# The end of each expert pass: when the last gated pair is turned, and what ScalarE and VectorE do before the next input

### What does this kernel compute?

```python
def moe_swiglu(h, w_r, b_r, wg, wu, wd):
    logits = (h @ w_r + b_r).astype(F32)
    probs = jax.nn.softmax(logits, axis=-1)
    top_v, top_i = lax.top_k(probs, TOP_K)          # TOP_K = 2, N_EXPERTS = 8
    top_v = top_v / jnp.sum(top_v, axis=-1, keepdims=True)
    combine = jnp.sum(jax.nn.one_hot(top_i, N_EXPERTS, dtype=F32) * top_v[..., None], axis=-2)
    y = jnp.zeros_like(h)
    for e in range(N_EXPERTS):                       # inner width D_FF_EXPERT = 1408
        y = y + combine[..., e:e + 1] * swiglu(h, wg[e], wu[e], wd[e])
    return y
```

### What does the change do?

On TensorE the last pair is turned ahead of the next gather. On ScalarE and VectorE the last down tile and the last pair are split ahead of the next pass's first gate/up tile; that tile's first half stays ahead of the take of the next input, and its second half comes after it.

```diff
@@ TensorE, end of a pass @@
                     down(ET - 3)
+                    turn_hidden(PAIRS - 1)
                     pe.wait_ge(from_slot_ready, i + 2)
                     pe.wait_ge(x_added, i * 4 + 6)
                     gather(i + 2)
-                    turn_hidden(PAIRS - 1)
                     down(ET - 2)
                     down(ET - 1)
@@ ScalarE @@
-                def gate_up_leading(i, t):
+                def gate_up_leading(i, t, halves=(0, 1)):
                     act.wait_ge(sem_exp[t], i * 16 + 16)
-                    for a in range(2):
+                    for a in halves:
...
                     leading(ET - 2)
-                    gate_up_leading(i + 1, 0)
                     leading(ET - 1)
+                    hidden_leading(PAIRS - 1)
+                    gate_up_leading(i + 1, 0, (0,))
                     take_input(i + 2)
-                    hidden_leading(PAIRS - 1)
+                    gate_up_leading(i + 1, 0, (1,))
                     gate_up_leading(i + 1, 1)
@@ VectorE @@
-                def gate_up_rest(i, t):
-                    for a in range(2):
+                def gate_up_rest(i, t, halves=(0, 1)):
+                    for a in halves:
...
                     rest(ET - 2)
-                    gate_up_rest(i + 1, 0)
                     rest(ET - 1)
+                    hidden_rest(PAIRS - 1)
+                    gate_up_rest(i + 1, 0, (0,))
                     take_input(i + 2)
-                    hidden_rest(PAIRS - 1)
+                    gate_up_rest(i + 1, 0, (1,))
                     gate_up_rest(i + 1, 1)
```

### What did one profiled run look like?

One profiled execution on the slowest core, in us unless ns is written; L12 is line 12 of the kernel. 1 busy time (PEld: TensorE's weight loads), 2 busy tenths in 40 slices (PEclk: granted clock), 3 DMA queues, 4 the chain that ended last, 5 costly groups with the idle time before them and its releaser, 6 DMA issues.

```text
span 1454.4 us, 20738 instructions
## 1 busy us (share of the span) xinstructions
PE 1396.8 (96%) x7822; PEld 1148.8 (79%) x7822; DVE 982.6 (68%) x1474; ACT 632.5 (43%) x997; POOL 186.6 (13%) x136
## 2 busy tenths in 40 slices
PE   6999999989999999999999999899999999999996
PEld 4787788658788888888879887687888888888885
DVE  3756876764634443444378786646898898898896
ACT  3443334642310110100036434645676776676674
POOL 0049970000000000000005940000000000000000
PEclk9999999989999999999999999989999999999998
DMA  9344443412422322323234213159977978977940
GB/s 397 133 174 173 174 174 117 174 59 99 155 94 87 113 91 87 108 81 109 97 113 174 88 59 131 44 220 407 351 296 307 350 297 305 353 292 309 355 170 29
DMA packets 30882, 267.08 MB, mean 184 GB/s; under 512 B 3424, under 2 KB 3552, under 8 KB 4960
## 3 DMA queue, kind: packets, MB, share of 16 engines
q1 hardware_dynamic: 30816, 266.16, 48.5%
HBM read 265.09 MB, written 1.05 MB: 183 GB/s over the span
## 4 chain that ended last, share of the span: by engine, by line
PE 83%; DVE 7%; ACT 4%; issue 3%; DMA 3%; SPq 0%; DVEq 0%; ACTq 0%
PE ps L535 38%; PE ps L991 17%; PE ps L1011 7%; PE ps L854 4%; PE ps L557 3%; PE ps L718 2%; DMA sb_arena<-mod 2%; PE ps L542 2%; PE ps L683 1%; PE ps L754 1%; PE ps L773 1%; DMA sb_arena<-in 1%; DVE sb_egu_lo L2009 1%; DVE sb_ew_lo L2020 1%; PE ps L582 1%
## 5 line engine op out<-in xcount | busy, mean ns | idle before, releaser
L535 PE MATMUL ps<-sb_h_hi,sb_w_hi 128*128 128x512 f32 (+1 forms) x640 | 241.8, 378 | 1.5 <-DVE sb_w_lo L1542 1.1
L535 PE MATMUL ps<-sb_h_hi,sb_w_lo 128*128 128x512 f32 (+1 forms) x640 | 239.5, 374 | 0.0
L535 PE MATMUL ps<-sb_h_lo,sb_w_hi 128*128 128x512 f32 (+1 forms) x640 | 239.4, 374 | 0.0
L991 PE MATMUL ps<-sb_egu_lo,sb_h_lo 128*128 128x512 f32 (+1 forms) x384 | 144.7, 377 | 0.0
L535 PEld LDWEIGHTS ps<-sb_h_hi,sb_w_hi 128*128 128x128 f32 x640 | 121.1, 189 | 27.2 <-DVE sb_w_lo L1542 2.0
L535 PEld LDWEIGHTS ps<-sb_h_hi,sb_w_lo 128*128 128x128 f32 x640 | 121.0, 189 | 21.6
L535 PEld LDWEIGHTS ps<-sb_h_lo,sb_w_hi 128*128 128x128 f32 x640 | 121.1, 189 | 20.6
L1541 DVE CAST sb_w_hi<-sb_arena 128x2048 fp32r<-128x2048 f32 (+1 forms) x38 | 45.5, 1196 | 129.2 <-PE ps L535 116.6
L2009 DVE TENSOR_TENSOR sb_egu_lo<-sb_arena,sb_con_r 128x1024 fp32r<-128x1024 f32 x98 | 115.3, 1218 | 15.2 <-ACT sb_con_r L1362 15.1
L2020 DVE TENSOR_TENSOR sb_ew_lo<-sb_arena,sb_ew_hi 128x1024 fp32r<-128x1024 f32 x88 | 107.2, 1218 | 11.6 <-ACT sb_ew_hi L1375 11.6
L2155 POOL TENSOR_SCALAR sb_arena<-sb_arena,sb_small 128x512 f32<-128x512 f32 (+1 forms) x60 | 106.2, 1770 | 5.9
(11 more groups left out here) (325 smaller groups left out, 3043.4 us busy)
## 6 DMA issues: line engine op xcount, KB each, us to landing
sb_arena<-experts SPq DMA_DIRECT2D x90, 1536.0 KB, 8.7
sb_arena<-mod SPq DMA_DIRECT2D x48, 1024.0 KB, 5.2
sb_arena<-in SPq DMA_DIRECT2D x24, 1024.0 KB, 5.6
sb_arena<-gate SPq DMA_DIRECT2D x11, 1024.0 KB, 4.8
sb_arena<-up SPq DMA_DIRECT2D x11, 1024.0 KB, 4.7
sb_arena<-out SPq DMA_DIRECT2D x8, 1024.0 KB, 5.7
sb_arena<-down SPq DMA_DIRECT2D x8, 1024.0 KB, 4.8
sb_arena<-down SPq DMA_DIRECT2D x4, 768.0 KB, 4.2
```

Of the source, the lines that this page charges most:

```text
L535: ins = pe.matmul(o, left[a], right[b], start=(k == first and n == 0), stop=(k == final and n == len(PRODUCTS) - 1))
L991: ins = pe.matmul(o, x[:, k, :], w[:, span, :], start=(k == 0 and n == 0), stop=(k == KD - 1 and n == 2))
```

### How long did it take before?

| | before |
|---|---|
| median of three runs | 1454.64 us |
| profiled execution, span | 1454.4 us |
| TensorE (PE) busy | 1396.8 us, 96% |
| VectorE (DVE) busy | 982.6 us, 68% |
| ScalarE (ACT) busy | 632.5 us, 43% |
| from 996.4 to 1436.0 us (8 passes): PE / DVE / ACT busy | 431.59 / 390.69 / 317.01 us |

### Faster or slower?

Slower: a run takes 0.65% more time than it did.

The changed kernel takes 1465.47 us (median of six runs, 1461.49 to 1469.64); beside them the kernel before has 1455.10 us (1453.73 to 1459.92). The ratio is 1.0065, with a 95% interval of 1.0051 to 1.0079: slower by over half a per cent.

What follows compares the result with a forecast made beforehand. The prediction took ScalarE's unbroken chain after the gather, passed on through VectorE to a full TensorE, to bound the passes; seven boundaries at 0.85 us added 6.0 us, giving 1460.0 us, range 1452.5 to 1463.0.

Steps and rivals of the forecast that it cites:

- mechanism for the passes: At pass boundaries, a further half tile (about 1.0 us) behind the input take delays ScalarE, then VectorE, then TensorE.
- That the removed wait would bring nothing: Ahead of the last down product TensorE's 0.84 us wait goes, but the gain is spent ahead of the gated product.
- The size per pass: At each of seven boundaries between passes, TensorE comes about 0.85 us later and the delay stays: 6.0 us.
- ScalarE's 0.95 us more: After the input take, a half of about 1.0 us replaces a 0.15 us copy; the turn delays the gather 0.1 us.
- how close TensorE already was to VectorE: At the gated product after the third tile, TensorE already waited 0.15 us for VectorE, so VectorE's delay passes on.
- The last pass: At its end the take of the output waits for ScalarE instead of the down product; nothing is gained.
- The total: Whole kernel: 1460.0 us, range 1452.5 to 1463.0; chances 0.04 faster by over 0.5%, 0.76 within, 0.20 slower.

### Why the prediction missed its range, though its mechanism for the passes held

**The main cause.** The change puts the second half of the next pass's first gate/up tile (1.06 us on ScalarE) behind the take of the next input. ScalarE then works without a pause up to the leading part of the third tile, which VectorE and TensorE wait for. TensorE's idle time ahead of the third tile's products became 1.50 us, for 0.84 us taken away elsewhere, and a pass (one expert, from gather to gather) grew from 54.51 to 55.38 us. Moving only that half in the kernel before gave passes of 55.43 us and 1463.08 us beside 1455.87; leaving the tile whole in the changed kernel gave 54.43 us and 1453.95 us, and leaving the half where the change puts it but making one of ScalarE's two down tiles only behind the third tile gave 54.42 us and 1455.17 us. That settles the cause of the longer pass from both sides.

**That the removed wait would bring nothing: right.** The forecast was that the 0.84 us gained ahead of the last down product are spent before the third tile. With the last pair turned ahead of the gather and the first tile left whole, 0.51 us reappeared ahead of the third tile and 0.23 us more ahead of the first turn (TensorE's transpose of a gated pair). Only with one of ScalarE's down tiles taken out of the chain as well did the kernel gain, from 1454.66 to 1448.39 us, while taking out that down tile alone left it at 1455.00 us.

**The size per pass: right.** 0.85 us was forecast and 0.88 us came, 6.1 us over seven passes where 6.0 us was said. The step was read from two distances: ScalarE's 0.95 us more, which came as 0.92 us (0.81 us between the take and the second tile, and 0.11 us by the later gather), and how close TensorE already was to VectorE (a wait of 0.15 us ahead of the first turn).

The Trainium skill, page "ScalarE: Activation LUTs", section "What ACT_TABLE_LOAD costs", gives 186 ns plus 0.833 ns an element for an activation with immediate scale and bias, and an overlap of about 93 ns with the next one. Worked out for 1024 elements that is an estimate of 1.04 us, of which an estimated 0.95 us count in a row. The trace agrees: 1.06 us for the half tile, and 0.95 us from its start to the next one's (1049.87 to 1050.82).

**The last pass: wrong, the step that failed.** The forecast put what comes after the last boundary at nothing: the take of the output would wait for ScalarE instead of for the down product. From the start of the last gather to the end of the span it took 27.36 us before and 28.00 us after, 0.64 us more. It waited for VectorE. In the last pass VectorE also splits the output. Between the take of the input and that output it had, before, the last pair's short rest and the second tile of a further pass; after the change it has the second half of the first tile there too. The forecast had looked at ScalarE alone there. Timeline of the end, first the kernel before, then the changed one:

```profile
1434.95 1.27 ACT L1355 ACTIVATE sb_h_lo<-ps,sb_tiny 128x512 fp32r<-128x512 f32 x2 [0.98 <-PE ps L1011]
1435.67 0.75 DVE L1992 SCALAR_TENSOR_TENSOR sb_small_r<-ps,sb_tiny,sb_h_lo 128x512 fp32r<-128x512 f32 x1 [0.27 <-ACT sb_h_lo L1355]
```

```profile
1439.79 2.35 DVE L2010 TENSOR_TENSOR sb_egu_lo<-sb_arena,sb_x_r 128x1024 fp32r<-128x1024 f32 x2
1440.39 1.26 ACT L1355 ACTIVATE sb_h_lo<-ps,sb_tiny 128x512 fp32r<-128x512 f32 x2
1442.06 0.75 DVE L1993 SCALAR_TENSOR_TENSOR sb_small_r<-ps,sb_tiny,sb_h_lo 128x512 fp32r<-128x512 f32 x1
```

Counted from the last gather (1427.04 and 1432.80 us), ScalarE starts the output after 7.91 us before and 7.59 us now, and VectorE after 8.63 us before and 9.26 us now, when its weight tile is done. With the pair ahead but the tile whole this end took 26.98 us (1425.62 to 1452.6), so here too it is the half tile that costs. A further 0.11 us is the turn that stands ahead of the first gather in the loop (56.28 us instead of 56.17 between the first two gathers).

**The total: too low, and the range with it.** The forecast added 7 x 0.85 = 6.0 us to 1454.64 us, which makes 1460.6 us, and said 1460.0, up to 1463.0; it put 0.76 on a result within half a per cent and 0.20 on a slower one, which came. Passes, first gather and end make 6.1 + 0.11 + 0.64 = 6.9 us, about 1461.5 us from that same median: inside the range. The timed runs gave 1465.47 us beside 1455.10, and on another occasion 1464.17 us beside 1455.87. So the 0.64 and 0.11 us that the forecast left out do not by themselves explain the miss. The rest of 1.4 us (8.3 - 6.9) to 3.5 us (10.4 - 6.9) stays open, and the forecast had no term for it and left only 3 us above its value for what differs between executions.

Three things bear on this rest. The two profiled executions of the changed kernel, of 1460.8 and 1458.7 us, have passes of 55.38 and 55.37 us; 2.0 of the 2.1 us between them lie ahead of the first gather (988.84 and 986.85 us), so before any expert pass. In five variants of the two kernels, with pieces of this change put in or left out, the difference of the medians to the kernel before departs by -1.2 to +1.9 us from the difference that the traces show from the first gather on. So a rest of 1.4 us is no more than they have, but one of 3.5 us is larger. And the time goes with the mean granted clock. Eleven timed runs of the changed kernel have one from 0.979 to 0.984, the slowest (1469.64 us) 0.979 and the fastest (1460.46 us) 0.984; of 23 runs of the kernel before, those at 0.984 have a median of 1455.2 us and those at 0.981 of 1458.7 us. At equal granted clock the changed kernel is slower by 5.3 us (0.984), 5.5 (0.981), 6.6 (0.980) and 7.7 us (0.982), from one to six runs on each side, which is near the 6.9 us of the traces. In the profiled executions of both kernels the clock over the seven passes was 1.00, at the upper of its two levels of 1.2 and 2.4 GHz, and lower only in other stages (0.80 and 0.81 behind the last gather). Whether the change brought lower clocks about, or these runs happened to have them, was not tried.

### What carries over to other kernels?

When a wait is removed, look for the next chain that joins the same loop. Here two chains ran almost level over the boundary of the passes, with TensorE 0.15 us behind VectorE at the first turn: shortening one was worth at most 0.08 us a pass, and lengthening the other by 0.92 us cost 0.88 us. Count what an engine must do between the event that frees it (here the end of the gather) and the piece that others wait for; work that can be done while the engine idles ahead of that event must not be put behind it. The Trainium skill, page "Perfetto Trace Analysis", section "Optimization Strategies", says to optimize the engines that block the critical path when the matmul engine idles. Here that paid only for both blocking chains at once: 53.50 us a pass with the last pair ahead and one down tile out of ScalarE's chain, against 54.43 us with the first alone, 54.56 us with the second alone and 54.51 us with neither.

### What did the runs show that had not been expected?

An engine at 43% busy over the kernel, and 71% in the passes, had a part in setting the pace: ScalarE has 275 us of work in the 388 us of the seven passes after the change (view of the windows, busy time of each engine), and yet a piece of 1 us in the wrong place cost 0.9 us in every pass.

```profile
core 0: us, PE busy (x) PEld busy (x) DVE busy (x) ACT busy (x) POOL busy (x), PEclk, DMA share, GB/s
1045.12:1432.80 387.68, 377.10 (x1928) 314.84 (x1926) 339.92 (x442) 275.34 (x357) 0.00 (x0) 1.00 0.76 292
```

The gains of the two steps were almost wholly joint: turning the last pair ahead of the gather, with the first tile whole, gave 0.08 us a pass, moving one down tile behind ScalarE's third gate/up tile gave -0.05 us, and both together gave 1.01 us. In time that is 1448.39 us beside 1454.66.
